# A new order for filter, modulation and norm work in the opening of a two-layer diffusion step

## The edit

The sum and difference of `w3` move from VectorE to GpSimd, which signals once for both, and TensorE's third wait on that signal goes. On TensorE the turn of row 2 comes right after its product, and `energies(1)` right after the product of row 3, ahead of the transposes of the norm; `root_turn(1)` comes ahead of `spectrum(0, 0)`. On ScalarE the first filter's roots, the copy of row 2 and the second filter's squares come ahead of the norm, and the second filter's roots ahead of the modulation. On VectorE the norm comes after the second energy sums and the inversion of the first roots; the taps of the second filter come ahead of the modulation. The scratch row of `bias_taps` gets another place. The bank order follows TensorE's order.

```diff
@@ bank order
     mod_stage("start", 2)
+    B.stage("modT2", 1)
     mod_stage("start", 3)
+    B.stage("energy1", 1)
     B.stage("rootT0", 1)
     B.stage("convT", 1)
-    B.stage("modT2", 1)
     B.stage("modT3", 1)
     B.stage("hT0.0", 6)
-    B.stage("energy1", 1)
     B.stage("spec1.1", NT)
+    B.stage("rootT1", 1)
     B.stage("spec0.0", NT)
-    B.stage("rootT1", 1)
@@ GpSimd
             load(pool, in_bias, gain[:, 0, 0, :], d["norm_mix"][0].rearrange("(p j) -> p j", j=KT))
+            loaded(pool, in_filt3)
+            pool.tensor_tensor(wsum, w3[:, 0::2, :], w3[:, 1::2, :], ALU.add)
+            pool.drain()
+            pool.tensor_tensor(w3[:, 1::2, :], w3[:, 0::2, :], w3[:, 1::2, :], ALU.subtract)
+            pool.drain().then_inc(w3_ready, 1)
             pool.wait_ge(piece_full[5], goal[5])
@@ TensorE
                             pe.wait_ge(w3_ready, 2)
                             pe.wait_ge(sin_done, 2)
-                        if od == 0 and t == 0 and r == 1:
-                            pe.wait_ge(w3_ready, 3)
...
             mod_turn(1)
             mod_step("start", 2)
+            mod_turn(2)
             mod_step("start", 3)
+            energies(1)
             root_turn(0)
...
-            mod_turn(2)
             mod_turn(3)
             for t in range(NT):
                 mixer_turn(0, t)
-            energies(1)
             spectrum(1, 1)
+            root_turn(1)
             spectrum(0, 0)
-            root_turn(1)
             spectrum(1, 0)
@@ ScalarE
             mod_step("start", 1)
+            energy_roots(0)
+            mod_step("start", 2)
+            for t in range(NT):
+                filter_squares(1, t)
             loaded(act, in_x)
             for t in range(NT):
                 norm_tile(0, t)
-            energy_roots(0)
-            mod_step("start", 2)
             mod_step("start", 3)
-            for t in range(NT):
-                filter_squares(1, t)
+            energy_roots(1)
             act.wait_ge(moda_ready, MODA_ORDER.index((0, 0)) + 1)
             for t in range(NT):
                 modulate_tile(0, 0, t, "hT0.0", 2 * t)
-            energy_roots(1)
@@ VectorE
-                if i == 0:
-                    loaded(dve, in_filt3)
-                    dve.tensor_tensor(wsum, w3[:, 0::2, :], w3[:, 1::2, :], ALU.add)
-                    dve.drain().then_inc(w3_ready, 1)
-                else:
-                    dve.tensor_tensor(w3[:, 1::2, :], w3[:, 0::2, :], w3[:, 1::2, :], ALU.subtract)
-                    dve.drain().then_inc(w3_ready, 1)
...
-                tap = energy_rows[1][0:1, :, :]
+                tap = raw[1][0:1, :, :]
...
             energy_sums(0)
+            imaginary_copies(0)
+            bias_taps(0)
+            mod_add(1)
+            mod_add(2)
+            energy_sums(1)
+            root_inverse(0)
             norm(0)
-            imaginary_copies(0)
-            mod_add(1)
-            bias_taps(0)
-            root_inverse(0)
...
-            mod_add(2)
             mod_add(3)
-            energy_sums(1)
+            bias_taps(1)
             for t in range(NT):
                 modulate_tile(0, 0, t, "hT0.0", 2 * t + 1)
-            bias_taps(1)
             imaginary_copies(1)
             root_inverse(1)
```

## The computation

```python
h = jnp.sin(fr * (z @ w1 + b1)); h = jnp.sin(fr * (h @ w2 + b2))
h = (h @ w3 + b3).reshape(n, 2, 2, HY_DIM)          # order, direction, channel
h = h * jnp.exp(-t01[:, None] * deltas[None, :])[:, None, None, :]
filt2n = jnp.concatenate([h_fwd, zeros, h_bwd[:0:-1]], axis=0)
filt2n = filt2n * lax.rsqrt(jnp.sum(filt2n * filt2n, axis=0, keepdims=True) + EPS)
spec = jnp.fft.rfft(filt2n, axis=0)
...
hidden_in = rmsnorm(x, gain) * (1 + scale(c)) + shift(c)   # scale, shift: c @ w_mod + b_mod
u = hidden_in @ w_in                                      # input projection of layer 0
```

## Baseline

| what | value |
|---|---|
| time, median of 3 runs | 908.2 us (905.02 to 910.99) |
| time of the profiled execution | 908.2 us |
| its span | 906.4 us |
| its mean granted TensorE clock | 0.942 |
| PE busy | 800.5 us (88%) |
| DVE, ACT, POOL busy | 361.3, 278.7, 108.0 us |
| chain that ended last | PE 70%, DMA 12%, DVE 8%, ACT 4% |
| first matmul of the input projection | 69.17 us |

### One profiled run, no edit

One profiled execution on the slowest core, in us unless ns is written; L12 is line 12 of the kernel. 1 busy time (PEld: TensorE's weight loads), 2 busy tenths in 40 slices (PEclk: granted clock), 3 DMA queues, 4 the chain that ended last, 5 costly groups with the idle time before them and its releaser, 6 DMA issues.

```text
span 906.4 us, 11813 instructions
## 1 busy us (share of the span) xinstructions
PE 800.5 (88%) x4211; PEld 459.0 (51%) x4211; DVE 361.3 (40%) x828; ACT 278.7 (31%) x648; POOL 108.0 (12%) x153
## 2 busy tenths in 40 slices
PE   7999999989879986999977798879899979999860
PEld 4468755435434554555435446546554555555430
DVE  4760642650443341421213464574552433322114
ACT  1651122202630241222212436555530432222111
POOL 1400000011000013010113011210200031010120
PEclk8999999999879997999998899999999988999995
DMA  8991333399932296999995974202119388999965
GB/s 287 362 347 63 105 124 102 115 310 291 335 122 93 97 339 198 385 412 408 411 358 165 395 250 168 95 1 95 48 39 374 121 288 318 409 410 410 384 242 212
DMA packets 84182, 219.56 MB, mean 242 GB/s; under 512 B 9526, under 2 KB 19391, under 8 KB 83805
## 3 DMA queue, kind: packets, MB, share of 16 engines
q1 hardware_dynamic: 73822, 197.89, 60.2%
q0 software_dynamic: 8800, 17.38, 5.7%
q10 hardware_dynamic: 1504, 3.56, 1.0%
HBM read 214.18 MB, written 14.83 MB: 253 GB/s over the span
## 4 chain that ended last, share of the span: by engine, by line
PE 70%; DMA 12%; DVE 8%; ACT 4%; issue 3%; SPq 2%; DVEq 1%; POOLq 0%; ACTq 0%; POOL 0%
PE ps L945 62%; DMA arena<-in_moe_w_up_dram 5%; PE ps L952 5%; PE ps L1182 2%; DMA xn<-y_rows 2%; DVEq L1980 1%; DMA h_rows<-xn 1%; DMA ring<-in_w_mod_dram 1%; DMA hT<-h_rows,rows_in 1%; DVE negmax L2044 1%; DMA hT<-h_rows,row_now 1%; SPq L704 1%; PE ps L1196 1%; DVE xn L2442 1%; DMA mod_rows<-modrow 1%
## 5 line engine op out<-in xcount | busy, mean ns | idle before, releaser
L945 PE MATMUL ps<-arena 128*64 128x256 f32 (+11 forms) x1164 | 231.3, 444 | 15.7 <-DMA arena<-in_moe_w_up_dram 5.7
L945 PEld LDWEIGHTS ps<-arena 128*64 128x64 f32 (+3 forms) x1164 | 125.0, 165 | 101.8 <-issue 62.7
L945 PE MATMUL ps<-ring,hT 128*128 128x512 f32 (+2 forms) x384 | 133.1, 507 | 4.5 <-issue 3.9
L945 PE MATMUL ps<-ring,arena 128*64 128x256 f32 (+1 forms) x784 | 111.3, 431 | 5.6 <-DMA ring<-in_moe_w_down_dram 4.2
L945 PEld LDWEIGHTS ps<-ring,hT 128*128 128x128 f32 x384 | 73.1, 192 | 62.5 <-issue 58.1
L945 PEld LDWEIGHTS ps<-ring,arena 128*64 128x64 f32 x784 | 53.9, 137 | 51.5 <-issue 29.9
L1633 ACT ACTIVATE arena<-ps 128x256 f32<-128x256 f32 (+4 forms) x94 | 42.2, 463 | 86.6 <-PE ps L945 83.0
L952 PE MATMUL ps<-ident,arena 128*128 128x128 f32 (+2 forms) x332 | 50.9, 293 | 16.4 <-DVE hT L2050 3.9
L945 PE MATMUL ps<-hT,ring 128*128 128x384 f32 x192 | 62.1, 486 | 0.0
L2376 DVE TENSOR_TENSOR arena<-arena,ps 128x128 f32<-128x128 f32 x37 | 10.7, 288 | 124.0 <-ACT arena L1741 124.0
L952 PEld LDWEIGHTS ps<-ident,arena 128*128 128x128 f32 (+2 forms) x332 | 39.5, 143 | 36.8 <-issue 15.3
(11 more groups left out here) (313 smaller groups left out, 868.9 us busy)
## 6 DMA issues: line engine op xcount, KB each, us to landing
ring<-in_w_mod_dram SPq DMA_DIRECT2D x48, 1024.0 KB
ring<-in_moe_w_down_dram SPq DMA_DIRECT2D x22, 1024.0 KB
ring<-in_moe_w_gate_dram SPq DMA_DIRECT2D x38, 512.0 KB
ring<-in_moe_w_up_dram SPq DMA_DIRECT2D x38, 512.0 KB
arena<-in_moe_w_gate_dram SPq DMA_DIRECT2D x36, 512.0 KB, 9.8
arena<-in_moe_w_up_dram SPq DMA_DIRECT2D x36, 512.0 KB, 12.3
arena<-in_moe_w_down_dram SPq DMA_DIRECT2D x15, 1024.0 KB, 9.2
ring<-in_ev_w_in_dram SPq DMA_DIRECT2D x9, 1024.0 KB
```

What stands on the lines that cost most here:

```text
L945: mm = pe.matmul(out, lhsT, rhs, **kw)
```

## Measured

The changed kernel takes 919.03 us in the median of four runs (915.92 to 922.59), the kernel before 909.6 us in four. The changed kernel is slower.

What follows compares the result with a forecast made beforehand. The prediction took TensorE to bound the kernel from 40 to 69 us; waits of 0.8, 2.4 and 4.6 us made 7.8 us, with no clock credit, giving 916.3 us, 0.9% slower, range 910.5 to 920.5.

Steps and rivals of the forecast that it cites:

- TensorE has no slack here, so each new wait counts: From 40 to 69 us TensorE bounds the kernel, running without a gap, so any new wait is paid in full.
- Three new waits, together 7.8 us: TensorE waits 0.8 us for row 2's copy, 2.4 before the energy product, 4.6 before the last turn.
- no credit: The 24 transposes' low clock (0.65; 4.2 us against 2.8 at full clock) was expected to remain, so no gain.
- GpSimd takes nothing off the path: Filter-weight sum and difference on VectorE ended before the warm-up matmuls did, so moving them to GpSimd saves nothing.
- The sum: Waits total 7.8 us; the projection starting at 69 us and weight loads paced by it shift about 8 us.
- The rival: Spread small turns leave the clock high, giving back 1.4 us; ScalarE and VectorE hide the waits: 906.8 us; no separate chance.

## Afterwards

### Why the prediction was right in direction and too small

The kernel became slower by 1.24% (interval 0.81 to 1.67), to 919.03 us. The main cause is the new order of the work between the turn of modulation row 1 (a turn is 16 small matmuls that transpose a row) and the input projection: this stretch grew from 28.85 to 38.60 us. With the order alone, and nothing moved to GpSimd, the ratio was 1.0104 (1.0069 to 1.0139) and the stretch 38.48 us. With the move to GpSimd alone they were 1.0015 (0.9985 to 1.0044) and 29.07 us.

The prediction was 916.3 us, 0.9% slower, with 0.55 for a change within 1%. The direction held. The time lay in its range, in part by luck, as a wait that was forecast too long stood against costs that were not forecast at all. The likeliest outcome it named, a change within 1%, did not come. Step by step:

- **TensorE has no slack here, so each new wait counts.** Right as far as the runs tell. The kernel before shows no idle time in the stretch, and with the order alone the stretch grew by 9.63 us, which fits the 1.04% that it cost.
- **Three new waits, together 7.8 us.** Right in kind and place, too large in size: 6.00 us. The turn of row 2 waited 0.87 us for the copy of its row (forecast 0.8). The energy product, the sum of the second filter's squares over partitions, waited 1.34 us for the sums of VectorE (forecast 2.4), because the product of row 3 before it ran at a lower clock for 2.83 us instead of 1.82 and filled a part of the wait. The last turn waited 3.79 us (forecast 4.6) for a row copy that stood behind a norm that waited for the inverted roots. When the norm was put back into the kernel with the order alone, this wait went, the stretch fell from 38.48 to 34.10 us, and the ratio from 1.0104 to 1.0047 (1.0016 to 1.0079). In the fully changed kernel the same edit took the stretch to 33.69 us, but the ratio stayed at 1.0121 (1.0074 to 1.0168) in four runs.
- **The clock: "no credit".** This is the step that failed. The prediction saw the transposes at a clock of 0.65 in the kernel before, 1.4 us longer than at full clock, assumed that the loss would stay as it was, and charged nothing more. In fact the same 158 instructions took 32.60 us of TensorE's busy time instead of 28.85: a term of 3.75 us that the sum lacked. The kernel before runs its last two turns together, and in the stretch the clock falls once, over the transposes. In the new order the two are apart, and it is low behind each: the product of row 3 ran at 0.65 (2.83 us), the energy product and the turn of the roots at 0.50 (3.18 us instead of 1.78), the transposes at 0.52 (5.17 us instead of 4.29). Another 0.49 us is not the clock's: the two turns took 3.48 us together and 3.97 apart. Only a part of the term lengthened the stretch beyond the forecast, as the slower product of row 3 filled a wait. With the norm put back into the kernel with the order alone, only 1.64 us of waits were left, and the busy time was still 32.46 us.
- **GpSimd takes nothing off the path.** It took nothing off, but the step missed that it could add: for as long as GpSimd worked on its two operations VectorE was held, and three operations that took 1.80 us took 5.82. The turn of row 1 started at 42.40 to 45.51 us in the four kernels with this move and at 38.44 to 42.60 in four executions without it. What this costs in the end stays open: the interval of the move alone ends at 0.44%.
- **The sum.** 6.00 and 3.75 make 9.75 us where 7.8 were forecast. The smaller sum put the forecast just below 1%, and the larger share of the chances with it. The sum is also loose by some tenths, which changes nothing: 48.9 to 51.2 us is a wait of 2.3 us, not 2.4, and 7.8 us on 908.2 make 916.0, not 916.3.
- **The rival, that the spread turns keep the clock high and the other engines hide the waits.** Wrong on both: 6.00 us of waits stayed, and even with all three filled with idle matmuls the clock still fell, to 0.54 and 0.68, behind the turns of rows 2 and 3.

Not settled: the price of GpSimd's part, and how much of the 3.75 us comes from the waits and how much from the turns. That the separated turns are the cause of the low clock is read from where it falls; the new order with its last two turns back to back was not tried, and neither was filling the waits to their length and no longer.

### What to carry to other kernels

Where one engine has no idle time, a new order can only add waits, unless it changes how fast that engine runs; so follow each moved item to the last of what it needs, on every engine, and look for a short item (here a copy of 0.60 us) that has come to stand behind a long one. Then price the work behind the new gaps at the lower clock, where the trace of the kernel before already shows a low clock behind such work. Keeping that work in one place is what these rows suggest; it was not tested by itself. When the time of one run varies by several microseconds, compare a stretch between two fixed points of TensorE's own list, and take the price in time from many runs.

### What the runs showed of the hardware

- The opening is not the same from one execution to the next. The first filter product of the unchanged kernel started at 20.39 us in one execution and at 18.59 in another, and the second filter's products took 5.42 us in the one, at a clock of 1.00, and 7.11 in the other, at 0.76. By the turn of row 1 (40.32 and 40.22 us) and by the projection both were level (69.17 and 69.33 us).
